# Latent Hyena mixer: projection and long convolution joined in one phase, filter folds given to VectorE

**Profile.** The page is one execution under the profiler, slowest core; times in us unless marked ns, Lnnn a source line. Parts: engine busy times, 40 slices in busy tenths (PEclk is TensorE's granted clock), DMA queues, the critical chain, the costliest instruction groups (busy, mean ns, idle before and its releaser), DMA issues.

```text
span 3152.7 us, 35911 instructions
## 1 busy us (share of the span) xinstructions
PE 2958.8 (94%) x14351; PEld 1636.7 (52%) x14351; DVE 1509.0 (48%) x2813; ACT 723.7 (23%) x1521; POOL 428.7 (14%) x298
## 2 busy tenths in 40 slices
PE   8999899999889899788998999999989987999998
PEld 5888443787744344446756433333345544444443
DVE  5994852898393335785575221111144753111212
ACT  1211542121162210212124111010025642111111
POOL 3554000645200000440001100000000000000000
PEclk9999999999999899899999999999999998999999
DMA  5452002447200321210412899999922004999997
GB/s 227 151 209 81 27 1 110 152 181 276 80 1 26 119 84 63 81 54 15 177 70 87 359 385 394 384 385 379 392 91 80 1 3 166 419 421 421 421 421 290
DMA packets 89891, 605.80 MB, mean 192 GB/s; under 512 B 10806, under 2 KB 11607, under 8 KB 19328
## 3 DMA queue, kind: packets, MB, share of 16 engines
q1 hardware_dynamic: 79776, 575.70, 45.5%
q0 software_dynamic: 4432, 15.73, 1.7%
q10 hardware_dynamic: 5520, 12.09, 1.1%
HBM read 592.47 MB, written 11.01 MB: 191 GB/s over the span
## 4 chain that ended last, share of the span: by engine, by line
PE 62%; DVE 8%; ACT 2%; issue 1%; DMA 0%; another core or an unknown queue 0%; ACTq 0%; DVEq 0%; SPq 0%; PEldq 0%
PE ps L1396 8%; PE ps L2850 7%; PE ps L2812 7%; PE ps L2863 4%; PE ps L2829 4%; PE ps L2893 4%; PE ps L1105 3%; PE ps L3143 2%; PE ps L2700 2%; PE ps L2902 2%; PE ps L2616 2%; PE ps L2717 2%; PE ps L1783 2%; PE ps L3304 1%; DVE mem L1322 1%; PE ps L1502 1%
## 5 line engine op out<-in xcount | busy, mean ns | idle before, releaser
L624 PE MATMUL ps<-mem 128*128 128x256 f32 x1792 | 393.1, 381 | 12.2 <-DVE mem L654 10.8
L624 PEld LDWEIGHTS ps<-mem 128*128 128x128 f32 x1792 | 340.5, 191 | 64.2 <-DVE mem L654 14.3
L569 POOL TENSOR_TENSOR mem<-mem 128x512 f32<-128x512 f32 (+1 forms) x160 | 300.0, 1875 | 536.1 <-DVE mem L865 275.0
L767 DVE SCALAR_TENSOR_TENSOR mem<-mem 128x1024 f32<-128x1024 f32 x160 | 256.9, 1646 | 13.1 <-DMA mem<-in_ada_w 13.0
L1396 PE MATMUL ps<-mem 128*128 128x512 f32 (+1 forms) x768 | 256.1, 496 | 2.9 <-ACT mem L1213 2.9
L2850 PE MATMUL ps<-mem 128*64 128x512 f32 x1024 | 223.3, 594 | 0.0
L2812 PE MATMUL ps<-mem 128*64 128x512 f32 x1024 | 222.5, 592 | 0.7 <-ACT mem L2746 0.7
L1396 PEld LDWEIGHTS ps<-mem 128*128 128x128 f32 x768 | 148.4, 194 | 109.9 <-issue 98.3
L654 DVE TENSOR_TENSOR mem<-ps,mem 128x256 f32<-128x256 f32 x308 | 121.5, 419 | 111.9 <-PE ps L624 68.5
L1105 PE MATMUL ps<-mem 128*128 128x512 f32 x384 | 169.6, 597 | 1.8 <-DVEq L169 1.8
L3002 DVE TENSOR_TENSOR mem<-ps,mem 128x512 f32<-128x512 f32 x16 | 11.1, 692 | 313.7 <-PE ps L2812 313.7
(11 more groups left out here) (420 smaller groups left out, 4170.3 us busy)
## 6 DMA issues: line engine op xcount, KB each, us to landing
mem<-in_moe_w SPq DMA_DIRECT2D x384, 1024.0 KB, 13.7
mem<-in_w_in SPq DMA_DIRECT2D x48, 1024.0 KB, 7.2
mem<-in_ada_w SPq DMA_DIRECT2D x48, 1024.0 KB, 4.9
mem<-in_hy_w_in SPq DMA_DIRECT2D x24, 1024.0 KB, 6.8
mem<-in_w_out SPq DMA_DIRECT2D x12, 1024.0 KB, 6.0
mem<-in_k_win_l SPq DMA_DIRECT2D x8, 1024.0 KB, 7.0
mem<-in_hy_w_out SPq DMA_DIRECT2D x8, 1024.0 KB, 4.9
mem<-in_sw_w_in SPq DMA_DIRECT2D x6, 1024.0 KB, 6.9
```

The lines of the kernel that those rows point to most:

```text
L569: gp(out, x, y, op).then_inc(A.mark(sem), 1)
L624: m = mm(seven(l, unit), x[:, k, :], y[:, k, :], start=(k == 0), stop=(k == 3))
L767: stt(PRODUCT if again else w, w, 1.0, C_ROWS[:, z, :], ALU.mult, ALU.mult, accum_out=mod(layer, b // KD, b % KD, z))\
```

**Timings so far.**

| | us |
|---|---|
| median of 3 runs | 3152.48 |
| lowest, highest | 3152.22, 3155.56 |
| profiled execution, its own time | 3154.77 |
| span of its trace | 3152.7 |
| TensorE busy in the span | 2958.8 (94%) |
| VectorE busy | 1509.0 (48%) |
| ScalarE busy | 723.7 (23%) |
| GpSimd busy | 428.7 (14%) |

**Task.**

```python
def hyena_mixer(h, w_in, b_in, short_w, short_b, w1, b1, w2, b2, w3, freq, filt_bias, w_out, b_out):
    L = h.shape[1]
    u = centred_depthwise_conv(h @ w_in + b_in, short_w, short_b)
    v, x1, x2 = jnp.split(u, 3, axis=-1)
    filt = hyena_filters(L, w1, b1, w2, b2, w3, freq)
    z = x1 * two_sided_fft_conv(v, filt[:, 0, 0], filt[:, 0, 1], filt_bias[0])
    z = x2 * two_sided_fft_conv(z, filt[:, 1, 0], filt[:, 1, 1], filt_bias[1])
    return z @ w_out + b_out
```

**Modification.** The two phases become one (`pe_hy_lat` and its fellows; one phase fewer in the program).

- The prologue goes between the projection's tiles: the turn of unit 0 after tile 6, unit 0's filters after tiles 8 and 10 (before: 17 and 19), its spectrum after tile 14, unit 1's filters after tiles 16 and 18. They use banks 4 to 7. VectorE folds unit 0's data after its tile 3, forms the even sums after 7, and works on the filters one and two tiles behind TensorE. GpSimd folds unit 1's data after VectorE's eighth tile.
- Tiles 13 and 21 wait until VectorE has used a unit's eight filter blocks; unit 1's spectrum waits for ScalarE's copies of tiles 20 to 23.
- The filter fold is VectorE's alone. In a unit, the 8 additions for one half of the tokens come before gate 0, those for the other half after gates 0 and 2, four each (before: one half only, after gates 0 and 1, four each). `f_ready` goes.
- GpSimd starts its products with `x1` for unit n only once the first data item of unit n+1 is done (`c_ready`).
- `UT` moves to its own place, as `KS` is in use during the projection. Windows are loaded between the chunks, and slots are freed at other tiles.

```diff
+        assert ym.at + 2 * (T + 2) <= AR_END, ym.at
         FB = v(FB_, 512, p=1)
         UNITS = [(0, 0), (1, 0), (0, 1), (1, 1)]
+        HY_C_AT, HY_WIN_AT = (0, 2, 4, 8, 12, 14), (6, 10, 16, 18)
 
 
         HEP, HEM, HOM, HOP = 2, 3, 1, 0
```

The fold on VectorE, and where the steps are put:

```diff
                 A.e.wait_ge(*A.last)
                 tt(y.HE[0:1, 0, 0, :], y.HE[0:1, 0, 0, :], FB, ALU.add).then_inc(A.mark(biased), 1)
 
-        def filter_fold(A, add, y, j, half, x0, x1, sem=None):
+        def dve_filter_fold(A, y, j, half):
 
             ra, rb, rc, rd = (y.HE[:, m, j, :] for m in range(4))
-
-            def made(out, one, two, op, sem=None):
-                add(out, one, two, op).then_inc(A.mark(sem), 1)
-
-            if A.last:
+            x0, x1 = y.Q[:, 0, :], y.Q[:, 1, :]
+            A.e.wait_ge(*A.last)
+            if half == 0:
+                tt(x0, ra, rb, ALU.add).then_inc(A.mark(), 1)
+                tt(x1, ra, rb, ALU.subtract).then_inc(A.mark(), 1)
                 A.e.wait_ge(*A.last)
-            if half == 0:
-                made(x0, ra, rb, ALU.add)
-                made(x1, ra, rb, ALU.subtract)
+                tt(ra, rc, rd, ALU.add).then_inc(A.mark(), 1)
+                tt(rb, rc, rd, ALU.subtract).then_inc(A.mark(), 1)
+            else:
+                tt(rc, x0, ra, ALU.add).then_inc(A.mark(), 1)
+                tt(rd, x0, ra, ALU.subtract).then_inc(A.mark(), 1)
                 A.e.wait_ge(*A.last)
-                made(ra, rc, rd, ALU.add)
-                made(rb, rc, rd, ALU.subtract)
-            else:
-                made(rc, x0, ra, ALU.add)
-                made(rd, x0, ra, ALU.subtract)
-                A.e.wait_ge(*A.last)
-                made(ra, x1, rb, ALU.add)
-                made(rb, x1, rb, ALU.subtract, sem)
-
-        def dve_filter_fold(A, y, j, half):
-
```

```diff
+        HY_FILTERS_AT = ((8, 10), (16, 18))
+        HY_TURN_AT, HY_SPECTRUM_AT = 6, 14
...
             def spectrum(n, lo=0, hi=4 * ne):
+                at = 0 if n else 4
                 if lo == 0:
...
+                    A.e.wait_ge(S["filter_folded"], n + 1)
+                    if n >= 2:
+                        A.e.sem_inc(S["w_used"], ne)
                         A.e.wait_ge(S["turned_out"], 2 * ne * n)
...
+                    elif n == 1:
+                        A.e.wait_ge(S["aux_act"], 21 + i)
...
+            def filters(n, j, at=0):
+                for m in range(4):
+                    if j:
+                        A.e.wait_ge(S["filter_used"], 4 * (ne * n + j - 1) + m + 1)
+                    elif n:
+                        A.e.wait_ge(S["act_out"], 4 * ne * n - 3 + m)
+                    else:
+                        A.e.wait_ge(S["turned_out"], m + 1)
+                    pe_filter(A, y, j, m, at + m)
...
+            for j in range(24):
+                if j % 4 == 0:
+                    st.n = first + HY_C_AT[j // 4]
+                    s = st.get()
+                if j >= 4:
+                    A.e.wait_ge(S["aux_act"], j - 3)
+                if j == 13:
+                    A.e.wait_ge(S["filter_used"], 4 * ne)
+                if j == 21:
+                    A.e.wait_ge(S["filter_used"], 8 * ne)
...
+                    if k == 0 and j in (4, 8, 12, 13, 16):
+                        m.then_inc(S["w_used"], 2)
+                    if k == 0 and j == 21:
+                        m.then_inc(S["w_used"], 4)
+                m.then_inc(A.mark("aux_full"), 1)
...
+                if j == HY_TURN_AT:
+                    turn(0, 4)
+                if j == HY_FILTERS_AT[0][0]:
+                    A.e.wait_ge(S["const_in"], 16 * 8)
+                    A.e.wait_ge(S["i_ready"], 1)
+                if j == HY_FILTERS_AT[1][0]:
+                    A.e.wait_ge(S["filter_in"], 48)
+                for n in range(2):
+                    if j in HY_FILTERS_AT[n]:
+                        filters(n, HY_FILTERS_AT[n].index(j), 4)
+                if j == HY_SPECTRUM_AT:
+                    spectrum(0)
+            st.n = first + HY_SLOTS[0]
+            for n in range(LAST + 1):
+                data(n)
                 if n < LAST:
-                    spectrum(n + 1, 0 if n < 0 else 3)
+                    spectrum(n + 1, 3)
                 if n + 2 <= LAST:
-                    filters(n + 2)
+                    A.e.wait_ge(S["filter_in"], 48 * (n + 2))
+                    for j in range(ne):
+                        filters(n + 2, j)
                 if n < LAST:
                     turn(n + 1)
-                if n >= 0:
-                    inverse(n)
+                inverse(n)
             end_phase(A)
```

VectorE's and GpSimd's loops, and ScalarE's steps between the tiles:

```diff
+                if j == HY_TURN_AT:
+                    turned(0)
+                if j == HY_FILTERS_AT[0][1] + 2:
+                    load_filter(1)
+                if j == HY_SPECTRUM_AT:
+                    spectrum(0)
+                if j == HY_FILTERS_AT[1][1] + 2:
+                    load_filter(2)
```

```diff
+            for j in range(24):
+                dve_taps(A, y, j, "aux_act")
+                if j == 3:
+                    A.e.wait_ge(*A.last)
                     hy_fold(A, tt, 0)
+                if j == HY_TURN_AT + 1:
+                    even(0)
+                for n in range(2):
+                    for t in range(ne):
+                        if j == HY_FILTERS_AT[n][t] + 1:
+                            filter(n, t, 4)
+                            dve_filter_fold(A, y, t, 0)
+                        if j == HY_FILTERS_AT[n][t] + 2:
+                            dve_filter_fold(A, y, t, 1)
+                            if t == ne - 1:
+                                dve_filter_split(A, y)
+            for n in range(LAST + 1):
+                products(n)
                 if n + 2 <= LAST:
-                    filters(n + 2)
+                    A.e.wait_ge(S["psum_full"], 4 * ne * (n + 2))
+                    for j in range(ne):
+                        filter(n + 2, j, 0)
+                    dve_filter_fold(A, y, 0, 0)
+                    dve_filter_fold(A, y, 0, 1)
                 for b in range(4):
-                    if n >= 0:
-                        gate(n, b)
-                    if n + 2 <= LAST and b < 2:
-                        dve_filter_fold(A, y, 0, b)
+                    gate(n, b)
+                    if n + 2 <= LAST and b in (0, 2):
+                        dve_filter_fold(A, y, 1, b // 2)
                     if n < LAST and b == 1:
                         even(n + 1)
                 if n + 2 <= LAST:
-                    A.e.wait_ge(S["f_ready"], n + 2)
                     dve_filter_split(A, y)
                 A.e.wait_ge(*A.last)
             end_phase(A)
```

```diff
             A.last, A.counts = None, {}
-            for n in range(-1, LAST - 1):
-                A.e.wait_ge(S["filter_used"], 8 * (n + 2))
-                filter_fold(A, gp, y, 1, 0, x0, x1)
-                filter_fold(A, gp, y, 1, 1, x0, x1, "f_ready")
-                if n >= 0:
-                    for b in range(4):
-                        z = y.U3[:, 4 * UNITS[n][0] + b, :]
-                        A.e.wait_ge(S["o_out"], 4 * n + b + 1)
-                        gp(z, z, y.U3[:, 8 + 4 * UNITS[n][0] + b, :], ALU.mult).then_inc(A.mark(), 1)
-                    A.e.wait_ge(*A.last)
+            A.e.wait_ge(S["dve_out"], 8)
+            A.e.wait_ge(S["turned"], 4)
+            hy_fold(A, gp, 1)
+            for n in range(2):
+                A.e.wait_ge(S["c_ready"], 4 * (n + 1) + 1)
+                for b in range(4):
+                    z = y.U3[:, 4 * UNITS[n][0] + b, :]
+                    A.e.wait_ge(S["o_out"], 4 * n + b + 1)
+                    gp(z, z, y.U3[:, 8 + 4 * UNITS[n][0] + b, :], ALU.mult).then_inc(A.mark(), 1)
+                A.e.wait_ge(*A.last)
                 A.e.wait_ge(S["turned"], 4 * (n + 2))
                 hy_fold(A, gp, n + 2)
             A.last, A.counts = None, {}
```

The order of the loads:

```diff
-            for y in HYENAS:
-                for c in range(12):
-                    st.load(a["hy_w_in_2"][c])
-                for c, _o in UNITS:
-                    for j in range(y.ne):
-                        st.load(a[f"k_win_{y.tag}"][c * y.ne + j])
-                for c in list(range(4)) * (2 * y.n):
-                    st.load(a["hy_w_out_2"][c])
+            for at in range(HY_SLOTS[0]):
+                pair, half = at // 2 * 2, at % 2
+                if pair in HY_C_AT:
+                    st.load(a["hy_w_in_2"][2 * HY_C_AT.index(pair) + half])
+                else:
+                    st.load(a["k_win_l"][2 * UNITS[HY_WIN_AT.index(pair)][0] + half])
+            for c in range(12):
+                st.load(a["hy_w_in_2"][c])
+            for c, _o in UNITS:
+                st.load(a["k_win_c"][c])
+            for c in list(range(4)) * 2:
+                st.load(a["hy_w_out_2"][c])
             experts(0)
             for c in range(6):
                 st.load(a["sw_w_in_2"][c])
```

(31 more changed lines are left out.)

218 lines of the change are left out of this document (122 added, 96 removed).

**Estimate beforehand.** TensorE alone paced the projection; after it TensorE waited for VectorE, also at two places between units. Stretch -46.44 + 5.4, moved passes +15.9, places -7.5: -32.6 off 3152.48 gives 3119.9 us, range 3112 to 3130.

**Effect.** Faster: a run takes 0.85% less time than it did.

The changed kernel takes 3126.03 us (median of four runs, 3125.58 to 3127.42) against 3152.35 us (3151.96 to 3155.56) for the kernel before beside it: a ratio of 0.9915, with a 95% interval of 0.9898 to 0.9932, or 26.3 us less. The forecast was 3119.9.

A forecast was written before the change was run, and what follows sets the result against it.

The forecast's parts named there:

- The stretch after the projection: From the projection's last tile to item 2 of unit 0: 5.4 us instead of 46.44, set by VectorE freeing the banks.
- What moves into the projection: Unit 0's spectrum, two filter groups and unit 0's turn add 15.9 us of TensorE passes; the rest that moves should hide.
- The places between units: Between units 0 and 1 and units 1 and 2, item 2 starts 4.0 and 3.5 us earlier, together -7.5 us.
- I take 4.4, as now: Between units, VectorE's split beside GpSimd's gates costs 4.4 us, as now, against 2.6 alone.
- Rival A: Places between units give nothing: GpSimd's gates delay the split, or TensorE stays at its lower clock; 3127.4 us, chance 0.12.
- A's second mechanism: At the places between units, broken waits leave TensorE at the lower clock: eight passes took 6.68 us, not 3.43.
- Rival B: Places between units give all, as GpSimd's gates yield to the split: -36.0 us, 3116.5 us; chance 0.10.
- GpSimd's hold at nothing: In the units, holding GpSimd's gates and folds delays no turn of TensorE: nothing, bounds 0 and +2 us.
- The base: Differences were worked out in the profiled execution of 3154.77 us and taken off the runs' median, 3152.48.
- C: Fold additions in the units are slow of themselves, 1.48 us each, from TensorE's and ScalarE's load: 3148.9 us; chance 0.03.
- D: The weight ring starves the projection, TensorE waiting for late chunks: slower, 3188.9 us if three land at 50 us; chance 0.02.

**Why the prediction was right, and where it was wrong.**

**The stretch after the projection: right.** 5.4 forecast, 5.32 measured, by the mechanism named.

**What moves into the projection: right.** The spectrum's 24 passes took 10.30 and a filter group 1.92, as priced, and nothing that was to hide showed. The projection grew by 14.6 and not 15.9 because its first tile ran at a lower clock in the profile of before, 10.18 us at a mean of 0.70 against 8.49 at 0.84 in after. Against the second profile of before it grew by 15.6. (In the projection of before lie two groups of eight filter passes, not one as the forecast says; no term rests on it.)

```profile
1082.88 10.18 PE L1396 MATMUL ps<-mem 128*128 128x512 f32 x16 [1.71 <-ACT mem L1213]
```

```profile
1083.91 8.49 PE L1582 MATMUL ps<-mem 128*128 128x512 f32 x16 [1.71 <-ACT mem L1213]
```

**The places between units: the step that failed, by its size.** It is "I take 4.4, as now" for the split. The 4.4 came from a place where two gates of GpSimd ran beside the split (2.94 x2). The change lets four start just then, as the forecast itself says. The split took 5.7: 2.6 alone, and 3.1 for the gates, 1.1 in its first half and 2.0 in its second. That is 1.3 more at each place than forecast. The kernels with the gates after the split and with the longer hold show that the gates are the cause: there the split takes 2.6. Rival A had set the collision at 6 us and the forecast at 1.8; the measured 3.1 lies between, nearer to the forecast.

The Trainium skill (SBUF — State Buffer, Who interferes with whom) has a VectorE instruction with two SBUF inputs and a GpSimd instruction that reads SBUF exclude each other for a whole instruction. The kernel in which GpSimd was not held agrees: one addition beside one gate of 1.78 us took 1.76, its neighbours 0.69. The forecast set the rule aside on the price of a place with fewer gates.

The other half of the miss is A's second mechanism, which the forecast put at nothing: it let TensorE go on at full speed after its wait, for "shorter idle pieces". The piece was 3.85 us, longer than the 3.40 of before, and four transforms and item 2 ran slow behind it. At the first place item 2 began when the transforms ended (1326.74), and not when the products had freed its banks (1325.56). The kernel with eight idle passes shows 2.4 us of the stage for that.

Together, the places and what follows gave 1.86 + 1.37 - 0.70 = 2.5 us of 7.5, so 5.0 are missing. With the clock kept, 2.5 are still missing (46.99 and 47.34, where the forecast has 46.0 at each, and 36.30 for 36.19), which is the split's 1.3 twice. The other 2.4 or 2.5 are the clock. Rival B's sum for places without contention, 5.7 and 5.2, holds where it applies: in the kernel that holds GpSimd longer they give 6.1 and 5.6, of which 1.8 is lost again where item 3 waits.

**GpSimd's hold at nothing: right.** No turn waited for it. Without it the time is 0.8 us lower, within the scatter, and the stage 1.4 longer.

**The base.** Stages predicted -32.6 and measured -29.0; the medians differ by 26.3. Two of the 2.7 us between are put down to the profiled execution of before, whose stage was 2.0 longer than in its second profile; against that profile the stage lost 27.0. This rests on two profiles of before, and which stage the median runs had is not known. The forecast took gains read from the longer stage off the median in full. The last 0.7 us is not told apart from the scatter of runs.

**Luck.** The time, 3126.03, is 6.1 above the forecast and 1.4 below rival A's 3127.4. That it lies in the range owes something to a range wide enough for A, whose second mechanism took half of what was missing. A's sum does not hold either: it gives the places nothing, and they gave 2.5.

C and D did not come about: additions cost 0.69 with TensorE and ScalarE at work, and no chunk of weights was late: TensorE was busy for all 189.40 us of the projection.

**What to carry to other kernels.**

Price an operation under contention by the number of instructions of the other engine that meet it, not by a duration read where fewer did; work that a semaphore holds back is moved, not removed, so look at what it meets in its new place. Waits of TensorE of some 4 us cost more than their length here (3.85 and 4.24): add what the passes behind such a wait lose in clock. Put the work that one engine must do alone where TensorE has passes of its own.

**What was not expected of the hardware.**

A wait of 3.85 or 4.24 us was followed by slow passes (four in 3.75 us; 32 in 16.52), one of 0.76 by none; three waits of 0.45, 2.47 and 2.23 us, with four passes between, had slow passes behind them too (2.70 for four, then 4.63 for eight). The same wait of 3.85 us did not always cost the same: four passes behind it took 3.75 us at the first place of after and 2.70 at the second. The mean granted clock at the place was 0.81 in after and 1.00 where eight passes filled the wait.

Four gates of GpSimd took 6.67 us beside the split, 5.40 to 5.91 where most of VectorE's operations beside them read PSUM. VectorE's operations with a PSUM input kept their 0.69 us throughout (0.48 for 256 columns), so the large losses are those of operations with both inputs in SBUF. Some operations with one SBUF input lost a little: a copy of one row took 0.56 us beside GpSimd's folds in after, 0.41 with GpSimd at rest in the kernel with the longer hold.
